# The causal mask of the score maxima moved from a TensorE matmul to a VectorE minimum in PSUM

## What was changed

A mask of 128x128 in f32, 3.0e38 on and below the diagonal and -1.0e30 above it, takes the place of the bf16 mask that TensorE added with an identity product. In each of the 16 diagonal units of a head, VectorE takes the minimum of the last 128 columns with that mask, in place in PSUM, and waits for its end before it reduces. The transposed scores keep their mask product. GpSimd makes one constant more.

```diff
-        after_b = m.sb("after_b", [P, P], BF16)
+        most_s = m.sb("most_s", [P, P])
...
-        FIRST_CONSTS, MASKS, CONSTS = 4, 10, 13
+        FIRST_CONSTS, MASKS, CONSTS = 4, 11, 14
...
+            pool.memset(most_s[:], BIG).then_inc(consts, 1)
...
-            pool.affine_select(out=after_b[:], in_=zero_b[:], compare_op=ALU.is_ge, fill=NEG, base=0,
+            pool.affine_select(out=most_s[:], in_=most_s[:], compare_op=ALU.is_ge, fill=NEG, base=0,
                                pattern=[[-1, P]], channel_multiplier=1).then_inc(consts, 1)
...  VectorE
                 def maximum(self, h, u):
                     i, c = u
                     n = MAX_OF[u]
+                    if n == 0:
+                        dve.wait_ge(consts, MASKS)
                     dve.wait_ge(scored, h * N_MAX + (n + 1))
+                    if c == i // QG:
+                        at = i * P - c * BLK
+                        corner = max_ps[:, n % 2, at:at + P]
+                        dve.tensor_tensor(corner, corner, most_s[:], ALU.min).then_inc(s_masked, 1)
+                        dve.wait_ge(s_masked, h * T + (i + 1))
                     dve.tensor_reduce(part_max[:, i, c:c + 1], max_ps[:, n % 2, 0:min(BLK, (i + 1) * P - c * BLK)],
                                       AX.X, ALU.max).then_inc(reduced, 1)
...  TensorE
                 def maximum(self, h, u):
                     i, c = u
                     n = MAX_OF[u]
-                    if n == 0:
-                        pe.wait_ge(consts, MASKS)
                     pe.wait_ge(k_high, h * GROUPS + (c + 1))
                     pe.wait_ge(q_high, h * GROUPS + (i // QG + 1))
                     wait_from(pe, reduced, h * N_MAX + n - 1)
                     end = (i + 1) * P
                     w = min(BLK, end - c * BLK)
-                    diag = c * BLK + w == end
-                    o = max_ps[:, n % 2, 0:w]
-                    mm = pe.matmul(o, qA[:, h % 2, i * P:end], kA[:, h % 2, c * BLK:c * BLK + w], start=True, stop=not diag)
-                    if diag:
-                        mm = pe.matmul(o[:, w - P:w], ident_b[:], after_b[:], start=False, stop=True)
-                    mm.then_inc(scored, 1)
+                    pe.matmul(max_ps[:, n % 2, 0:w], qA[:, h % 2, i * P:end], kA[:, h % 2, c * BLK:c * BLK + w],
+                              start=True, stop=True).then_inc(scored, 1)
...  TensorE, score
                     if diag:
+                        if s == 0:
+                            pe.wait_ge(consts, MASKS)
                         mm = pe.matmul(st_ps[:, s % 2, 0:P], ident_b[:], before_b[:], start=False, stop=True)
```

More of the change, by code:

```diff
@@ L1623, in attend_prompt @@
     GROUPS = T // QG
-    NEG = -1.0e30
+    NEG, BIG = -1.0e30, 3.0e38
     MAX_UNITS = [[(i, c) for i in range(QG * g, QG * (g + 1)) for c in range(g + 1)] for g in range(GROUPS)]
@@ L1681, in attend_prompt @@
         reduced = m.sem("reduced")
+        s_masked = m.sem("s_masked")
         max_ready = m.sem("max_ready")
@@ L1860, in _ @@
             pool.memset(v_hi[:, :, :, HEAD_DIM:HEAD_DIM + 1].bitcast(F32), 1.0).then_inc(consts, 1)
+            pool.memset(most_s[:], BIG).then_inc(consts, 1)
             pool.memset(zero_b[:], 0.0).then_inc(consts, 1)
             pool.memset(ident_b[:], 0.0).then_inc(consts, 1)
-            pool.wait_ge(consts, FIRST_CONSTS + 3)
+            pool.wait_ge(consts, FIRST_CONSTS + 4)
             pool.affine_select(out=ident_b[:], in_=ident_b[:], compare_op=ALU.not_equal, fill=1.0, base=0,
                                pattern=[[-1, P]], channel_multiplier=1).then_inc(consts, 1)
-            pool.affine_select(out=after_b[:], in_=zero_b[:], compare_op=ALU.is_ge, fill=NEG, base=0,
+            pool.affine_select(out=most_s[:], in_=most_s[:], compare_op=ALU.is_ge, fill=NEG, base=0,
                                pattern=[[-1, P]], channel_multiplier=1).then_inc(consts, 1)
```

## The computation

```python
s = jnp.einsum('bqhd,bkhd->bhqk', qi, k) * scale
s = s + fi.transpose(0, 2, 1)[..., :, None] - fk_t[..., None, :]
mask = k_pos[None, :] <= pi[:, None]
s = jnp.where(mask, s, -jnp.inf)
p = jax.nn.softmax(s, axis=-1)
return jnp.einsum('bhqk,bkhd->bqhd', p.astype(v.dtype), v)
```

## The kernel as it stood

| | |
|---|---|
| median of 3 runs | 3609.41 us (3606.98 to 3610.85) |
| profiled execution | 3603.7 us, span 3602.0 us |
| PE busy | 3398.0 us (94%) |
| DVE busy | 2191.7 us (61%) |
| ACT busy | 1788.3 us (50%) |
| POOL busy | 1658.8 us (46%) |
| 1690 to 2215 us of the span | PE 471.12, DVE 339.71, ACT 357.69, POOL 363.90 us busy of 525.00; granted TensorE clock 0.98 |

### Its profile

The page is one execution under the profiler, slowest core; times in us unless marked ns, Lnnn a source line. Parts: engine busy times, 40 slices in busy tenths (PEclk is TensorE's granted clock), DMA queues, the critical chain, the costliest instruction groups (busy, mean ns, idle before and its releaser), DMA issues. The chain is left out here.

```text
span 3602.0 us, 54566 instructions
## 1 busy us (share of the span) xinstructions
PE 3398.0 (94%) x17143; PEld 2679.3 (74%) x17143; DVE 2191.7 (61%) x3609; ACT 1788.3 (50%) x3707; POOL 1658.8 (46%) x1238
## 2 busy tenths in 40 slices
PE   7899999999999999997899998999999998899999
PEld 6678888777788877886666666777777776688787
DVE  4425456767755655554665664788888888544432
ACT  4411222544424464635677676777777775311222
POOL 2411314153545452211677777677787777122200
PEclk9999999999999999998999999999999999999999
DMA  7878687877788887886011113999999997544322
GB/s 252 310 222 287 212 277 239 295 261 245 266 277 280 281 276 228 255 242 192 13 33 39 42 36 107 328 343 348 342 350 346 350 349 244 202 160 158 142 88 79
DMA packets 425957, 810.17 MB, mean 225 GB/s; under 512 B 97693, under 2 KB 119109, under 8 KB 425690
## 3 DMA queue, kind: packets, MB, share of 16 engines
q1 hardware_dynamic: 413538, 799.67, 66.6%
q10 hardware_dynamic: 11584, 5.13, 0.5%
q0 software_dynamic: 576, 2.10, 0.2%
HBM read 674.11 MB, written 132.67 MB: 224 GB/s over the span
## 5 line engine op out<-in xcount | busy, mean ns | idle before, releaser
L1477 PE MATMUL prj_z_ps<-prj_w_hi,prj_h_ring 128*128 128x512 f32 x1792 | 725.2, 405 | 11.5 <-DMA prj_h_ring<-hops_scratch 6.9
L1479 PE MATMUL prj_z_ps<-prj_w_hi,prj_h_ring 128*128 128x512 f32 x1792 | 704.9, 393 | 0.0
L1478 PE MATMUL prj_z_ps<-prj_w_lo,prj_h_ring 128*128 128x512 f32 x1792 | 703.5, 393 | 0.0
L1905 POOL TENSOR_TENSOR pa_p_lo<-pa_probs,pa_p_hi 128x512 fp32r<-128x512 f32 (+1 forms) x320 | 367.5, 1164 | 161.4 <-ACT pa_p_hi L1918 142.7
L1477 PEld LDWEIGHTS prj_z_ps<-prj_w_hi,prj_h_ring 128*128 128x128 f32 x1792 | 340.4, 190 | 79.6 <-issue 7.3
L1479 PEld LDWEIGHTS prj_z_ps<-prj_w_hi,prj_h_ring 128*128 128x128 f32 x1792 | 339.3, 189 | 75.0
L2537 DVE TENSOR_TENSOR sa_kT_lo<-sa_t_ps,sa_kT_hi 128x512 fp32r<-128x512 f32 x512 | 334.0, 682 | 98.6 <-ACT sa_kT_hi L2427 96.3
L1478 PEld LDWEIGHTS prj_z_ps<-prj_w_lo,prj_h_ring 128*128 128x128 f32 x1792 | 340.3, 190 | 66.9
L2405 POOL TENSOR_TENSOR sa_v_lo<-shared_v_early,sa_v_hi 128x1024 fp32r<-128x1024 f32 x130 | 310.7, 2412 | 101.1 <-DVE sa_v_hi L2543 100.7
L2405 POOL TENSOR_TENSOR sa_v_lo<-sa_v_late,sa_v_hi 128x1024 fp32r<-128x1024 f32 x126 | 301.4, 2414 | 81.9 <-DVE sa_v_hi L2543 81.7
L2427 ACT CAST sa_kT_hi<-sa_t_ps 128x512 fp32r<-128x512 f32 x512 | 278.2, 594 | 74.7 <-PE sa_t_ps L2689 71.6
(11 more groups left out here) (424 smaller groups left out, 7422.2 us busy)
## 6 DMA issues: line engine op xcount, KB each, us to landing
prj_h_ring<-hops_scratch SPq DMA_DIRECT2D x448, 512.0 KB, 4.6
arena_k_raw<-in_cache_k_dram SPq DMA_DIRECT2D x512, 256.0 KB, 4.1
shared_v_early<-in_cache_v_dram SPq DMA_DIRECT2D x260, 256.0 KB, 4.4
sa_v_late<-in_cache_v_dram SPq DMA_DIRECT2D x252, 256.0 KB, 4.2
z_scratch<-prj_z_sb SPq DMA_DIRECT2D x224, 256.0 KB, 5.4
prj_raw<-in_w_main_dram SPq DMA_DIRECT2D x104, 256.0 KB, 5.8
arena_mg<-z_scratch SPq DMA_DIRECT2D x51, 512.0 KB, 4.6
hops_scratch<-prj_h_ring SPq DMA_DIRECT2D x32, 512.0 KB, 5.7
```

What stands on the lines that cost most here:

```text
L1477: pe.matmul(out, h[:, 0, k], hi, start=(k == 0), stop=False)
L1478: pe.matmul(out, h[:, 0, k], lo, start=False, stop=False)
L1479: mm = pe.matmul(out, h[:, 1, k], hi, start=False, stop=(k == HK - 1))
L1905: pool.tensor_tensor(p_lo[:, s % P_RING, 0:w], probs[:, s % P_RING, 0:w], p_hi[:, s % P_RING, 0:w].bitcast(F32), ALU.subtract).then_inc(pl ...
```

## A guess before measuring

In the prompt attention, in-order TensorE waits for the reduce two units back, and VectorE often ends last. Terms 9 + 4 + 6 - 6 gave 13 us slower; predicted 3621 us, range 3606 to 3636.

## Timing with the edit

Run time stayed within half a per cent, up by 0.27%.

The kernel after takes 3618.33 us (median of 10 runs, 3614.7 to 3621.51) beside 3608.29 us before: 10.0 us more, a ratio of 1.0027 (95% interval 1.0019 to 1.0035).

A forecast was written before the change was run, and what follows sets the result against it.

The forecast's parts named there:

- the even heads: Prompt attention, even heads with scans: eight minima of groups 2 and 3 mostly count at 0.35 us, 11 cut to 9 us.
- The removed matmuls: Prompt attention, TensorE: 128 mask matmuls gone, each moving what follows by 0.04 to 0.07 us; 5 to 9, say 6 us gained.
- The length of a minimum: VectorE, 128x128 out of PSUM: about 0.29 us from two evictions' line; 0.35 us a unit with the wait for its write.
- The maxima of group 0: Prompt attention: four minima a head, 32 in all, fall into steps without other maxima and are free.
- The units of group 1, three a step, in the four steps of group 0: Prompt attention: 32 minima in the chain from product to reduce to freed bank cost 0.2 us each, 6 us.
- The odd heads: Prompt attention, odd heads: about half of the eight minima of groups 2 and 3 count, 4 us.
- The other side that was named: Prompt attention: minima fall into gaps while other engines set the pace, only removed matmuls count, 3603 us; no separate chance given.

## Review

### Why the prediction was right, and which of its terms was off

**The direction and the size.** Forecast were 13 us slower by the sum, 3621 in a range of 3606 to 3636 (3621 is 11.6 us over the 3609.41 that it started from, not 13); measured were 10.0 us slower, 3618.33. That the sum came near is in part luck: its largest term, 9 us for the even heads, came to 5.0, and 2.9 of these stand in head 0, where the granted clock still changed, by something that the forecast did not name. The main cause: each of the 16 diagonal units of a head now has a 0.29 us minimum and a wait for its write between product and reduce, TensorE needs the reduce of two units back to go on, and so the minima cost 15.1 us (3618.33 with them, 3603.25 with no mask of the maxima at all). In the traces of heads 1 to 7, where they cost 10.9 us, 8.9 us of it is a later start of TensorE's maxima products behind the matmul before them. Against that, the removal of the mask matmuls gives back only 5.3 us (3608.56 to 3603.25).

**The removed matmuls: 6 us forecast, 5.3 measured.** The row called each 235 ns, 29.3 us in sum. Reading instead when the next matmul starts, 0.04 to 0.07 us later for a mask, was the step that carried this: 5.3 us over 128 is 0.041 us. The gain is not spread evenly. The trace with no mask gains 0.30 us in each of the late parts (group 3) of heads 1, 3 and 5, and 0.12 us in those of heads 2, 4 and 6 together.

**The length of a minimum: 0.29 us forecast, 0.289 measured**, off the line through two evictions of 256 and 512 columns. With the wait, the reduce starts 0.32 us behind the minimum's start (0.35 was taken), and 0.19 in a kernel whose minimum goes to another tile and whose reduce does not wait. That kernel took 3612.91 us: by the times about two thirds of the 15.1 us come with the instruction and a third with the wait, by the traces of heads 1 to 7 about half and half.

In the terms that follow, "measured" is the kernel after less the one with no mask of the maxima, in their traces, from the start of one step's Exp to that of another. From the first Exp to the last it is 14.6 us.

**The maxima of group 0, forecast free: 0.2 us in heads 1 to 7.** They stand alone in their steps.

**The units of group 1, three a step, in the four steps of group 0: 6 us forecast, 5.5 measured**, all heads. Without the mask these four steps take 8.75 us in head 5, with the minima 9.41.

**The odd heads: 4 us forecast, 3.9 measured**, 1.7 in group 1 and 2.3 in group 2. The forecast let about half of the 0.35 us a unit count, which is 5.6 us and not the 4 that it entered; measured are 0.12 us a unit.

**The even heads: 9 us forecast for four heads, 2.1 measured in heads 2, 4 and 6**, and 2.9 in the same steps of head 0, where the clock still changed. This is the step that failed. VectorE's timeline there has no gap for 13.7 us, and the forecast took that for an engine that sets the pace, so that a minimum counts with nearly its full 0.35 us. Measured are 0.13 us a unit in group 2 (1.6 us), as in odd heads, and 0.04 in group 1 (0.5 us). Why only 0.13 in group 2 was not looked into. In group 1, part of VectorE's busy time was waiting. VectorE's and GpSimd's timelines at the same place of head 4, first before, then after:

```profile
1989.65 1.29 POOL L1905 TENSOR_TENSOR pa_p_lo<-pa_probs,pa_p_hi 128x512 fp32r<-128x512 f32 x1 [0.69 <-ACT pa_p_hi L1918]
...
1990.12 1.09 DVE L2018 TENSOR_TENSOR_SCAN pa_cum<-pa_lf 128x128 f32<-128x128 f32 x1
...
1992.33 0.41 DVE L2018 TENSOR_TENSOR_SCAN pa_cum<-pa_lf 128x128 f32<-128x128 f32 x1
```

```profile
2000.59 1.28 POOL L1907 TENSOR_TENSOR pa_p_lo<-pa_probs,pa_p_hi 128x512 fp32r<-128x512 f32 x1 [0.69 <-ACT pa_p_hi L1920]
...
2000.69 0.29 DVE L2049 TENSOR_TENSOR pa_max_ps<-pa_max_ps,pa_most_s 128x128 f32<-128x128 f32 x1
2001.01 0.42 DVE L2051 TENSOR_REDUCE pa_part_max<-pa_max_ps 128x1 f32<-128x256 f32 x1
2001.35 0.82 DVE L2020 TENSOR_TENSOR_SCAN pa_cum<-pa_lf 128x128 f32<-128x128 f32 x1
```

The same scan over 128x128 takes 0.41, 0.82 or 1.09 us. All 32 scans of the kernel before (ns min/median/max):

```profile
L2018 DVE TENSOR_TENSOR_SCAN pa_cum<-pa_lf x32: 404/562/1379, 1710.9 to 2132.1; 128x128 f32<-128x128 f32 x32
```

At the place shown it ends 0.27 us behind GpSimd's instruction before the change (1991.21 and 1990.94), and 0.30 behind it after (2002.17 and 2001.87). So do all 16 scans of the kernel before that took 0.68 us or more: each began while an instruction of GpSimd ran and ended 0.28 to 0.30 us behind it, to the rounding of the rows. The minimum ahead of it pushed its start, by 0.28 us against GpSimd's (from 0.47 to 0.76), and not its end; the scan got shorter by that much. With the scans taken out of both kernels, group 1 of heads 2, 4 and 6 loses 0.37 to 0.39 us to the change, as odd heads do, where it had lost 0.06 to 0.13. The Trainium skill says in "SBUF — State Buffer", section "Who interferes with whom", that a VectorE instruction with two inputs in SBUF contends with a GpSimd instruction that reads SBUF, and that the order of issue decides which of the two is blocked. The scan reads two operands in SBUF, and its 0.41 to 1.09 us agree; that it was VectorE's scan that waited at these places is this trace's.

This wait is a small part of the miss. It hid about 0.3 us a head in group 1, some 0.9 us in three heads, and without the scans the change takes 3.4 us from heads 2, 4 and 6 in place of 3.1. Most of the miss is the price: nowhere in heads 1 to 7 did a group of steps pay more than 0.18 us for a minimum.

**Head 0, not in the sum as a case of its own: 3.7 us of the minima's cost**, of which 0.8 stand among the 5.5 above, where heads 1 to 7 have 1.4 to 1.8 us each. It is where the granted clock still rises. Windows of the two kernels, first before, then after; the first column of busy time is PE's, and after the columns of busy time come the granted clock, the DMA share and GB/s:

```profile
1723.40:1728.40 5.00, 4.88 (x29) 3.33 (x29) 4.45 (x10) 2.96 (x8) 4.56 (x4) 1.00 0.01 3
1726.00:1731.00 5.00, 3.84 (x20) 2.33 (x18) 4.49 (x7) 3.17 (x8) 3.99 (x5) 1.00 0.00 0
```

```profile
1721.10:1727.90 6.80, 4.79 (x24) 2.95 (x24) 6.67 (x11) 4.69 (x9) 4.07 (x4) 1.00 0.00 0
1727.90:1731.40 3.50, 3.50 (x10) 2.20 (x11) 2.69 (x7) 1.00 (x3) 2.48 (x2) 0.51 0.00 0
```

After, PE was busy for 4.79 of 6.80 us, waiting for VectorE in between, and then got 1.2 GHz (0.51 is the mean of the window) from 1727.9 to 1731.4 us, where the kernel before kept 2.4. Three weighing matmuls of 512 columns start 0.43 us apart there and 0.23 us apart elsewhere. The fall is not the whole of head 0's cost: over that head the mean granted clock is 0.88 before, 0.89 after and 0.90 with no mask. How much of the 3.7 us is the clock's stays open. Such a fall, later than 22 us behind the first Exp, came in other kernels whose reduce waits for a minimum: with each minimum done twice in heads 0, 3 and 7, with both the mask product and the minimum in head 0. It came neither in the kernel before nor with no mask nor with a minimum that the reduce does not wait for. But the kernel after without its scans had none either, each kernel was profiled once, and the mean clocks of the kernel after's ten runs lie between 0.978 and 0.982, so whether the fall comes in every execution is open.

**The other side that was named**, 3603 us if only the removed matmuls counted, is what the kernel with no mask measured, 3603.25. The minima found gaps for more than half of their 41 us (128 times 0.32), but not for the other 15.

### What to carry to other kernels

Moving small work from a busy engine to an idle one pays by what it moves the next start, not by its row's time, and costs by where it lands: here the mask matmuls, 29.3 us by their row, were worth 5.3, and 36.7 us of new VectorE work cost 15 although VectorE idled a third of the stage, because it stood between a product and the release of its bank. An engine without gaps in the timeline need not set the pace: here the minima in such a stretch, priced at nearly 0.35 us each, cost 0.04 to 0.13. Compare one instruction's lengths at several places first; where equal ones differ (0.41 and 1.09 us), the surplus can be a wait that new work fills for nothing. A step counter, such as the starts of one instruction that each step has once, reads differences of 0.1 us a head that the total hides.

### What the runs showed of the hardware that was not expected

- A scan of 128x128 on VectorE with both operands in SBUF took 0.41 us where no instruction of GpSimd held it up, and up to 1.38 us (in the kernel before) where one had begun ahead of it, and then ended 0.28 to 0.30 us behind that one. The minimum, with one operand in PSUM, was never lengthened. Its row by tile (ns min/median/max):

```profile
L2049 DVE TENSOR_TENSOR pa_max_ps<-pa_max_ps,pa_most_s x128: 270/290/300, 1693.4 to 2228.3; 128x128 f32<-128x128 f32 x128
```

- The wait for a write in place puts the reduce 0.13 us later (0.32 against 0.19 us from the minimum's start to the reduce's). Of the minima's cost it has a third by the times (5.4 of 15.1 us) and half by the traces of heads 1 to 7.
- TensorE's granted clock fell back to 1.2 GHz in head 0 of the kernel after, from 1727.9 to 1731.4 us, 28 us after the first Exp, behind 6.8 us with PE busy for 4.79.
- The idle time of TensorE shows a wait only in part. In heads 1 to 7 its maxima products had 5.0 us more idle time before them after the change than with no mask of the maxima, but started 8.9 us later in sum behind the matmul before them.
